# Hybrid trunk (S5, retention, HGRN2, gated MLP) on eight cores: places of the rotation's loads and angles, the first step's order, PSUM banks, GpSimd's and ScalarE's points, sample queries by twos

## The chip, the cores and the metric

One Trainium2 chip, all 8 cores, one launch. Each core works on one of the 8 prompts (2048 tokens) and on 16 of the 128 sample sequences (4 tokens each, 64 in all). No data passes between cores. The metric is the device time of the slowest core in microseconds, the median of the runs.

## The reference, cut to what matters

```python
for layer in range(2):
    h = rmsnorm(x, norm_mix[layer])
    if layer == 0:      # ab: S5 beside retention
        u, q, k, v, g = split(h @ w_in_ab)
        y_s5 = gelu(s5(u)); y_s5 *= sigmoid(y_s5 @ glu_w + glu_b)
        q, k = rotary(q, pos), rotary(k, pos)
        y_ret = silu(g) * norm(retention(q, k, v))       # 4 heads, 128x128 state
        y = concat(y_s5, y_ret) @ w_out_ab
    else:               # c: HGRN2, 8 heads, 128x128 state
        y = hgrn(...) @ w_out_c
    x = x + y
    h = rmsnorm(x, norm_ffn[layer])
    g = causal_conv3(h @ w_gate)
    x = x + (silu(g) * (h @ w_up)) @ w_down
```

The rotary tables are the sine and cosine of position times frequency. S5 is a diagonal complex recurrence with 64 states in each of 32 groups; its tables (powers, products with B and C) are worked out from the parameters at the start.

## The kernel before

The prompt is cut into four steps of 512 tokens (`s` = 0..3); step 1 (`SMP`) also carries the 64 sample tokens (width 576, in two spans of 288). The mixers run as (ab,0), (ab,1), (c,0), (c,1), (ab,2), (ab,3), (c,2), (c,3); the MLP of an earlier mixer's output is merged with the next mixer, so that (ab,0) runs alone, (ab,1) with MLP (0,0), (c,0) with (1,0), (ab,2) with (1,1), and so on. `program_order()` writes one list of points, `ORDER`; every engine's program walks that list and emits what it has to do at each point, so the place of a point is the place in all five queues. `merged()` spreads the MLP's pieces over the mixer's points in proportion to weights that stand beside the points. Each engine works strictly in its order; waits are on semaphores.

The points of an ab mixer (`ab_main`): `u`, `qk` projections; `col0`; for each tile t of 128 tokens `vg` (value and gate projections), `sc` (scores and transposed keys), `o` (output), `kv` (state), `yt` (VectorE's gating of the output), `ytr` (its transpose); S5's `sv` (input products, VectorE's rotation and scan, then GpSimd's output rotation `s5_out_pool`), `sy` (output products, VectorE's skip, ScalarE's Gelu); `last` (carry). In step 0 alone come `ye` (VectorE builds two tables, line 1024) and `tab` (TensorE's products K, line 1087, ScalarE's copies, and eight small DMAs into T). At `sy` 1 and `sy` 3, SyncE writes S5's output to DRAM (`unshuffle_sp`) and reads it back in another layout (y_in0). `glu` needs it. At `wait` in step 0 SyncE stores seven S5 tables to DRAM (line 1114).

`rope` of step s+1 loads the positions (`rope_sp`), VectorE works out the reduced angles (`rope_dve`, lines 1162 to 1135 of the helpers) and `sincos` has ScalarE take sine and cosine. In steps 0 and 2 both points of the next step stand behind `wait`, ahead of `glu`, and `glu_act` waits on them. Then come the squares of the next step's input (`xsq`, line 1948), their sums (`xss`, line 588), and the output projection (`out`, line 1834).

PSUM has eight banks; `point_products` gives each product its bank (P0, P1, X, Y, Z and three for the MLP), and `taken()` makes TensorE wait for the last reader of what the bank held.

In an MLP, point `G` f has TensorE make the gate product, and ScalarE its linear part (line 693, in step 1 with six copies around it); VectorE adds the other taps; `U` f has the up product, ScalarE's Silu (line 699), VectorE's product (line 735). The order is G f+1, U f.

The samples' states are streamed: unit i loads 256 KB of state, TensorE multiplies it by the queries (f32, 16 rows of output, line 1711 in ab, 2604 in c), makes the new part (lines 1715, 2608), VectorE updates and SyncE stores. 16 units in (ab,1), 32 in (c,1).

Of the kernel before, what the change touches and what calls it, by code (L numbers as in the profile page):

```python
# [228 lines left out]
def ab_main(s):  # L229
# [3 lines left out]
    p += [(("col0",), 0 if s == 0 else 4), (("vg", 0), 2), (("sc", 0), 3)]  # L233
    for t in range(NT):
        if t + 1 < len(ret_tiles(s)):
            p += [(("vg", t + 1), 4)]
# [10 lines left out]
        if t < 2 and s == 0:
            p += [(("ye", t), 0)]
    if s == 0:
        p += [(("ytr", NT - 1), 1), (("sy", 0), 5), (("sy", 1), 5)]  # L250
    p += [(("sy", 2), 5)] + ([(("ytr", NT - 1), 1)] if s > 0 else []) + [(("last",), 0), (("sy", 3), 5)]
# [402 lines left out]

def mlp_act(K, s, l, kind, *a):
# [6 lines left out]
    if kind == "G":  # L662
        f, = a
        cw2 = CL["convw"][0] + (l * 3 + 2) * FT
        cbo = CL["convb"][0] + l * FT
        gb, cb = F.gb[f % 2], F.cb[f % 2]
        if f == 0 and mlp_before(s, l) is None:
            K.act.wait_ge(S["x_ss"], 1, last(1))
        elif f == 0:
            K.act.wait_ge(S["f_ss"], *mlp_before(s, l), last(mlp_before(s, l)[0]))  # L670
        if s == SMP:
            if f >= 2:
                K.act.wait_ge(S["f_conv"], s, l, f - 2, end)
            K.act.wait_ge(S["f_tap"], 0, l, f, 0)
            nc.scalar.copy(out=gb[:, 0:2], in_=K.tails[:, l, :, f]).then_inc(S["f_ext"]("halo", l, f), 1)
            K.act.wait_ge(K.D["conv0_in"], l)
            nc.scalar.copy(out=F.ext[f % 2][:, :, 0:2], in_=F.bufT[:, f, :].rearrange("p (s j) -> p s j", j=2)).then_inc(S["f_ext"]("in", l, f), 1)
        for ci, (c0, n) in enumerate(spans(s)):
            n1 = min(n, SEGT - c0)
            b = bank(K, (gate(s), s, l, f, ci))  # L680
            K.act.wait_ge(S["f_gate"], s, l, f, ci)
            if s == SMP:
                nc.scalar.copy(out=gb[:, 2 + c0:2 + c0 + n1], in_=b[:, 0:n1]).then_inc(S["f_lin"]("copy", s, l, f, ci), 1)
            if n1 < n:
                nc.scalar.copy(out=F.ext[f % 2][:, :, 2:6], in_=b[:, n1:n].rearrange("p (s t) -> p s t", t=4)).then_inc(S["f_ext"](l, f), 1)
                K.act.wait_ge(S["f_ext"], "in", l, f)
                nc.scalar.copy(out=F.bufT[:, f, :].rearrange("p (s j) -> p s j", j=2), in_=b[:, n1:n].rearrange("p (s t) -> p s t", t=4)[:, :, 2:4]).then_inc(
                    S["f_ext"]("out", l, f), 1)
                K.act.wait_ge(S["f_ext"], "halo", l, f)
                nc.scalar.copy(out=K.tails[:, l, :, f], in_=b[:, n1 - 2:n1]).then_inc(S["f_ext"]("tails", l, f), 1)  # L690
            if f >= 2 and ci == 0:
                K.act.wait_ge(S["f_act"], s, l, f - 2, end)
            nc.scalar.activation(out=cb[:, c0:c0 + n], in_=b[:, 0:n], func=AF.Identity, bias=K.consts[:, cbo + f:cbo + f + 1],  # L693
                                 scale=K.consts[:, cw2 + f:cw2 + f + 1]).then_inc(S["f_lin"](s, l, f, ci), 1)
# [1006 lines left out]
def rets_unit_pe(K, i):  # L1701
# [9 lines left out]
    mm(bank(K, ("rq", "r", h))[32 * a:32 * a + 16, :], lhsT=L.qs32[:, h, 16 * a:16 * a + 16], rhs=flat(L.s0[i % R_SLOTS]), start=True, stop=True).then_inc(  # L1711
# [1563 lines left out]
```

## Time and profile before

| | |
|---|---|
| median of 3 runs | 2376.21 us (2375.98 to 2376.4) |
| the profiled execution's own time | 2367.2 us |
| its span (core 6, the slowest) | 2365.7 us |
| spans of the cores | 2347.2 to 2365.7 us |
| TensorE busy, mean granted clock | 1827.3 us (77%), 0.903 |
| VectorE, ScalarE, GpSimd busy | 1332.5, 985.6, 471.9 us |
| DMA | 283.8 MB, 120 GB/s |

Times in rows are microseconds from the span's start. "Idle before" in brackets is the engine's idle time ahead of an instruction and what ended it. SPq and POOLq stand for the issue of DMAs by SyncE and GpSimd.

### The profile page before, as it was taken

The numbers are of one execution on the slowest core, as the hardware profiler recorded it, in microseconds if no ns is written. First come the engines' busy times: TensorE is split into PE (matmuls) and PEld (weight loads), VectorE is DVE, ScalarE is ACT, GpSimd is POOL, SyncE is SP. The second block draws the span as 40 slices with busy tenths as digits, with TensorE's granted clock in tenths as the row PEclk, the third lists the DMA queues.
The fourth block names the chain that finished last, engine by engine and source line by source line (L and its number), as shares of the span: only waits on it lengthen the run. The fifth ranks groups of instructions, "written<-read, shape, count | busy, mean of one in ns | idle before, by whom it ended". The sixth has DMA issues, their size and how long they took to land.

```text
span 2365.7 us, 34951 instructions; the slowest of 8 cores (2347.2 to 2365.7 us)
## 1 busy us (share of the span) xinstructions
PE 1827.3 (77%) x10438; PEld 926.4 (39%) x10596; DVE 1332.5 (56%) x3180; ACT 985.6 (42%) x1890; POOL 471.9 (20%) x709
## 2 busy tenths in 40 slices
PE   5431888579898878777887866876698889888997
PEld 1220444225555644332254544333343334333343
DVE  7861555445545544455576573755556574556554
ACT  3331443225565653413355454432453455454422
POOL 2130012121212112233310220112112221222110
PEclk9755889799899989988999998998999999999999
DMA  7236535777565655577778646956576767675585
GB/s 147 62 50 145 92 68 91 150 164 133 101 112 97 106 101 90 88 162 170 169 151 204 110 80 134 185 102 115 107 130 103 129 104 125 107 129 99 121 147 120
DMA packets 161318, 283.83 MB, mean 120 GB/s; under 512 B 44000, under 2 KB 99424, under 8 KB 159584
## 3 DMA queue, kind: packets, MB, share of 16 engines
q0 software_dynamic: 59328, 211.84, 54.1%
q1 hardware_dynamic: 101808, 69.74, 10.3%
q8 instruction: 92, 1.51, 0.3%
q14 instruction: 90, 0.74, 0.1%
HBM read 461.04 MB, written 31.72 MB: 208 GB/s over the span
## 4 chain that ended last, share of the span: by engine, by line
PE 44%; DVE 20%; ACT 14%; issue 12%; DMA 8%; SPq 1%; DVEq 1%; POOL 0%; ACTq 0%; POOLq 0%; another core or an unknown queue 0%
PE ps L636 13%; PE ps L649 10%; PE ps L2309 6%; PE ps L1834 4%; PE ps L2321 2%; ACT arena L693 2%; DMA arena<-wgu 2%; DVE arena L735 2%; PE ps L1888 1%; DVE arena L783 1%; PE ps L1506 1%; DMA arena<-pos 1%; ACT L699 1%; DVE arena L1259 1%; DMA y_scr<-arena 1%
## 5 line engine op out<-in xcount | busy, mean ns | idle before, releaser
L636 PE MATMUL ps<-arena 128*128 128x512 bf16 (+1 forms) x3454 | 716.0, 357 | 91.0 <-DVE arena L735 46.2
L636 PEld LDWEIGHTS ps<-arena 128*128 128x128 bf16 x3520 | 341.2, 101 | 388.1 <-issue 151.9
L649 PE MATMUL ps<-arena 128*128 128x512 bf16 (+1 forms) x1732 | 339.6, 350 | 29.8 <-DVE arena L735 12.2
L693 ACT ACTIVATE arena<-ps,consts_sb 128x512 f32<-128x512 f32 (+1 forms) x220 | 156.6, 712 | 446.9 <-PE ps L636 327.0
L2309 PE MATMUL ps<-arena 128*128 128x512 bf16 (+1 forms) x943 | 207.0, 370 | 77.8 <-ACT arena L2757 33.3
L649 PEld LDWEIGHTS ps<-arena 128*128 128x128 bf16 x1760 | 170.9, 100 | 173.8 <-issue 46.3
L735 DVE TENSOR_TENSOR arena<-arena,ps 128x512 bf16<-128x512 f32 (+1 forms) x220 | 126.9, 589 | 162.2 <-ACT arena L699 125.1
L783 DVE SCALAR_TENSOR_TENSOR arena<-ps,consts_sb,arena 128x511 f32<-128x511 f32 x132 | 98.7, 748 | 195.2 <-ACT arena L693 195.0
L559 POOL DMA_DIRECT2D arena<-wgu x176 | 97.0, 552 | 555.9 <-PE ps L636 363.6
L746 DVE TENSOR_TENSOR x<-x,ps 128x512 f32<-128x512 f32 (+1 forms) x160 | 93.7, 592 | 156.3 <-PE ps L649 153.1
L2309 PEld LDWEIGHTS ps<-arena 128*128 128x128 bf16 x960 | 97.0, 104 | 175.6 <-issue 109.1
L1888 PE MATMUL ps<-arena 128*128 128x512 bf16 (+1 forms) x471 | 107.1, 379 | 32.5 <-DVE arena L2036 24.3
L699 ACT ACTIVATE arena<-arena 128x512 f32<-128x512 f32 (+1 forms) x176 | 112.8, 641 | 21.3 <-DVE arena L773 15.4
L1834 PE MATMUL ps<-arena 128*128 128x512 bf16 (+1 forms) x631 | 117.0, 345 | 4.6 <-ACT arena L598 4.1
L559 POOL DMA_DIRECT2D arena<-wd x96 | 52.8, 550 | 297.9 <-PE ps L636 214.9
L2484 DVE SCALAR_TENSOR_TENSOR Shg<-Shg,arena,ps 128x128 f32<-128x128 f32 x256 | 71.6, 342 | 58.8 <-PE ps L2472 53.5
L791 DVE SCALAR_TENSOR_TENSOR arena<-ps,consts_sb,arena 128x510 f32<-128x510 f32 x132 | 98.7, 747 | 5.0 <-DVE arena L783 0.5
L706 ACT ACTIVATE arena<-x 128x512 bf16<-128x512 f32 (+1 forms) x80 | 44.0, 554 | 136.9 <-DVE x L746 136.7
L588 PE MATMUL ps<-arena,mean 128*128 128x512 bf16 (+1 forms) x197 | 46.2, 360 | 63.4 <-ACT arena L1948 56.4
L606 DVE SCALAR_TENSOR_TENSOR arena<-x,consts_sb,arena 128x512 bf16<-128x512 f32 (+1 forms) x144 | 84.8, 642 | 16.8 <-ACT arena L598 16.8
L1834 PEld LDWEIGHTS ps<-arena 128*128 128x128 bf16 x640 | 62.6, 99 | 58.1 <-issue 9.0
L1888 PEld LDWEIGHTS ps<-arena 128*128 128x128 bf16 x480 | 48.5, 105 | 87.8 <-issue 58.5
(252 smaller groups left out, 2554.2 us busy)
## 6 DMA issues: line engine op xcount, KB each, us to landing
arena<-wgu POOLq DMA_DIRECT2D x176, 512.0 KB, 6.6
arena<-wd POOLq DMA_DIRECT2D x80, 512.0 KB, 6.7
arena<-wc POOLq DMA_DIRECT2D x64, 512.0 KB, 6.6
arena<-wab POOLq DMA_DIRECT2D x40, 512.0 KB, 7.9
arena<-wo POOLq DMA_DIRECT2D x32, 512.0 KB, 7.6
x<-xp SPq DMA_DIRECT2D x8, 1024.0 KB, 14.0
arena<-hg SPq DMA_DIRECT2D x32, 256.0 KB, 6.4
hg_s<-arena SPq DMA_DIRECT2D x32, 256.0 KB, 4.9
```

What stands on the lines that cost most here:

```text
L559: K.nc.gpsimd.dma_start(out=K.f_ring[n % F_RING][:, 0:words], in_=src).then_inc(K.D["f_in%d" % (n % F_RING)](s, l, kind, i), 16)
L636: ins = mm(bank(K, use)[:, 0:n], lhsT=w[:, 0 if kind == "G" else 1, k, :], rhs=F.hF[:, k, c0:c0 + n], start=k == 0, stop=k == KT - 1)
L649: ins = mm(bank(K, use)[:, 0:n], lhsT=w, rhs=F.actT[:, j, c0:c0 + n], start=j == 0, stop=j == FH - 1)
L693: nc.scalar.activation(out=cb[:, c0:c0 + n], in_=b[:, 0:n], func=AF.Identity, bias=K.consts[:, cbo + f:cbo + f + 1], scale=K.consts[:, cw2 ...
L699: nc.scalar.activation(out=cb[:, 0:width(s)], in_=cb[:, 0:width(s)], func=AF.Silu).then_inc(S["f_silu"](s, l, f), 1)
L735: v.tensor_tensor(out=F.actT[:, f % FH, c0:c0 + n], in0=F.cb[f % 2][:, c0:c0 + n], in1=bank(K, ("fu", s, l, f, ci))[:, 0:n], op=ALU.mult). ...
L746: v.tensor_tensor(out=xv, in0=xv, in1=bank(K, ("fd", s, l, half, mo, ci))[:, 0:n], op=ALU.add).then_inc(S["f_x"](s, l, half, mo, ci), 1)
L783: v.scalar_tensor_tensor(out=cb[:, 1:SEGT], in0=b[:, 0:SEGT - 1], scalar=w1, in1=cb[:, 1:SEGT], op0=M, op1=A).then_inc(S["f_tap"]("one", s ...
L791: v.scalar_tensor_tensor(out=cb[:, 2:SEGT], in0=b[:, 0:SEGT - 2], scalar=w0, in1=cb[:, 2:SEGT], op0=M, op1=A).then_inc(S["f_conv"](*(("two ...
L1834: ins = K.nc.tensor.matmul(bank(K, use)[:, 0:n], lhsT=w[:, mo % 2, k, :], rhs=K.L.yT[:, k, c0:c0 + n], start=k == 0, stop=k == KT - 1)
L1888: ins = K.nc.tensor.matmul(bank(K, use)[:, 0:n], lhsT=w[:, j % 2, k, :], rhs=L.hT[:, k, c0:c0 + n], start=k == 0, stop=k == KT - 1)
L2309: ins = K.nc.tensor.matmul(bank(K, use)[:, 0:n], lhsT=w[:, i % 2, k, :], rhs=L.hT[:, k, c0:c0 + n], start=k == 0, stop=k == KT - 1)
```

## The change

- `rope` and `sincos` of steps 1 and 3 move behind `glu`; their loads are issued by SyncE at `last` of step 0 and at `sy` 3 of step 2, ahead of the write of S5's output. `glu_act` no longer waits for the cosine; VectorE's `h` 0 of steps 1 and 3 does. The scratch of the angles moves into the space of the normed input, so `rope_dve` waits for the last Gelu.
- Step 0 gets an order of its own, `ab_first()`.
- In steps 1 to 3, `yt` stands ahead of `sv`, and GpSimd's S5 output has a point of its own, `sb`, behind `sv`. The weight of `s5s` goes from 4 to 14.
- The transposed keys go to bank P0 instead of X.
- In step 1 ScalarE's work for gate f+1 (`gate_act`, the old body in a function) stands behind Silu f, at `U` f, where it stood at `G` f+1.
- The sample queries of units i and i+1 are issued together at the even unit, after both states have landed.

```diff
@@ ab_main
+    if s == 0:
+        return p + [(x, 1) for x in ab_first()]
...
-        p += [(("sv", t), 6), (("yt", t), 2)]
+        p += [(("yt", t), 2), (("sv", t), 5), (("sb", t), 1)]
...
-        p += [(("s5s",), 4)] + ru[0:3] + [(("s5y",), 4)] + ru[3:] + [(("rend",), 8), (("ytr", NT), 4)]
+        p += [(("s5s",), 14)] + ru[0:3] + [(("s5y",), 4)] + ru[3:] + [(("rend",), 8), (("ytr", NT), 4)]
+def ab_first():
+    def step(t):
+        return [("sv", t), ("sb", t)]
+    p = [("col0",), ("vg", 0), ("sc", 0), ("ye", 0), ("ye", 1), ("tab",), ("vg", 1), ("o", 0), ("kv", 0), ("sc", 1), ("yt", 0)]
+    p += step(0) + [("ytr", 0), ("vg", 2)] + step(1) + [("o", 1), ("kv", 1)] + step(2) + [("yt", 1), ("vg", 3)] + step(3) + [("sc", 2)]
+    p += [("sy", 0), ("sy", 1), ("ytr", 1), ("sy", 2), ("last",), ("sy", 3), ("o", 2), ("kv", 2), ("sc", 3), ("yt", 2), ("ytr", 2)]
+    return p + [("o", 3), ("kv", 3), ("yt", 3), ("ytr", 3), ("wait",), ("glu", 0)]
@@ program_order
             if stage == "ab" and s in (0, 2):
-                at = [x for x, _ in main].index(m(("wait",)))
-                main[at + 1:at + 1] = [(("M", "ab", s + 1, (kind,)), 0) for kind in ("rope", "sincos")]
+                main += [(("M", "ab", s + 1, (kind,)), 0) for kind in ("rope", "sincos")]
@@ point_products
-        out += [(("asc", s, a[0]), Y), (("ktr", s, a[0]), X)]
+        out += [(("asc", s, a[0]), Y), (("ktr", s, a[0]), P0)]
@@ mlp_act
+    if kind == "G" and (s != SMP or a[0] % FH == 0):
+        gate_act(K, s, l, *a)
     if kind == "U":
         ...
+        if s == SMP and (f + 1) % FH != 0:
+            gate_act(K, s, l, f + 1)
@@ rope_dve
+    if s != 2 and s > 0:
+        K.dve.wait_ge(K.S["s_gelu"], s - 1, NT - 1, 1)
@@ rets_unit_pe (hgs_unit_pe in the same way)
-    K.pe.wait_ge(K.D["s0_in%d" % (i % R_SLOTS)], "r", i)
...
+    if i % 2 == 0:
+        for n in (i, i + 1):
+            K.pe.wait_ge(K.D["s0_in%d" % (n % R_SLOTS)], "r", n)
+        for n in (i, i + 1):
+            b = n % 4
+            mm(bank(K, ("rq", "r", h))[32 * b:32 * b + 16, :], ...)
@@ glu_act
-    if s in (0, 2):
-        K.act.wait_ge(S["cos"], "rope", s + 1)
@@ ab_dve, kind == "h"
+        if k == 0 and s in (1, 3):
+            K.dve.wait_ge(S["cos"], "rope", s)
@@ ab_pool
-    if kind == "sv":
+    if kind == "sb":
         s5_out_pool(K, s, *a)
@@ ab_sp
-    if kind == "rope" and s != 2:
-        rope_sp(K, s)
+    if kind == "last" and s == 0:
+        rope_sp(K, 1)
+    if kind == "sy" and a[0] == NT - 1 and s == 2:
+        rope_sp(K, 3)
```

## Rows read from the trace of the kernel before

**Rows 1.** The page's head and the chain that ended last (start, us, what)
```profile
PE 1827.3 (77%) x10438; PEld 926.4 (39%) x10596; DVE 1332.5 (56%) x3180; ACT 985.6 (42%) x1890; POOL 471.9 (20%) x709
...
191.85 30.95 DMA arena<-pos
```

**Rows 2.** Timeline between the first and second step (start, us, engine, line)
```profile
190.22 5.62 PE L1791 MATMUL ps<-arena 128*128 128x512 bf16 x16 [13.71 <-DMA arena<-y_scr]
...
196.39 0.54 POOL L552 DMA_DIRECT2D arena<-wo  x1 [3.15 <-PE ps L1791]
222.89 0.43 DVE L1162 TENSOR_SCALAR arena<-arena 128x512 f32<-128x512 f32 x1 [44.05 <-DMA arena<-pos]
...
230.91 0.68 ACT L1142 ACTIVATE arena<-arena 128x576 f32<-128x576 f32 x1
...
233.79 3.95 DVE L1823 TENSOR_TENSOR arena<-arena 128x512 bf16<-128x512 bf16 x4 [2.98 <-ACT arena L1808]
235.30 5.44 ACT L1948 ACTIVATE arena<-x 128x288 bf16<-128x288 f32 x16
...
244.80 15.81 PE L1834 MATMUL ps<-arena 128*128 128x512 bf16 x62 [1.94 <-ACT arena L598]
```

**Rows 3.** DMA issues from 180 to 260 us (KB each, us to landing)
```profile
arena<-wo POOLq DMA_DIRECT2D x1, 512.0 KB, 29.4
```

**Rows 4.** Busy time of the engines in a stretch of the first step
```profile
99.40:178.90 79.50, 29.55 (x326) 19.67 (x328) 54.78 (x149) 25.92 (x62) 28.09 (x36) 0.59 0.26 38
```

**Rows 5.** Timeline of the first step, one engine at a time
```profile
107.59 10.40 DVE L1024 TENSOR_TENSOR arena<-arena 128x1152 f32<-128x1152 f32 x6
...
120.84 4.29 PE L1506 MATMUL ps<-arena 128*128 128x512 bf16 x15 [0.33 <-issue]
...
148.32 1.41 PE L1087 MATMUL ps<-arena 64*16 64x128 bf16 x16 [0.78 <-DVE Sret L1614]
...
154.22 1.49 PE L1087 MATMUL ps<-arena 64*16 64x128 bf16 x16 [0.33 <-ACT arena L1096]
...
161.88 0.32 POOL L1306 COPY arena<-arena 128x4 f32<-128x4 f32 x2 [12.68 <-DVE arena L1291]
...
166.12 0.72 POOL L1313 TENSOR_TENSOR arena<-arena 128x256 bf16<-128x256 f32 x1
```

**Rows 6.** Timeline between the third and fourth step
```profile
1443.82 0.43 DVE L1162 TENSOR_SCALAR arena<-arena 128x512 f32<-128x512 f32 x1 [4.60 <-DMA arena<-cpos]
...
1449.48 0.43 DVE L1135 TENSOR_SCALAR arena<-arena 128x512 f32<-128x512 f32 x1
...
1461.29 5.55 PE L649 MATMUL ps<-arena 128*128 128x288 bf16 x33 [9.46 <-DVE x L746]
...
1472.72 7.50 PE L1834 MATMUL ps<-arena 128*128 128x512 bf16 x34 [2.19 <-ACT arena L598]
```

**Rows 7.** TensorE's longest wait from 250 to 560 us (in total, times, longest)
```profile
PE ps L1711 <- DMA arena<-ret: 23.6, 4, 12.7
```

**Rows 8.** Timeline of TensorE: untiled, row-tiled, and one sample query
```profile
167.04 0.59 PE L1328 MATMUL ps<-arena 128*128 128x64 bf16 x8 [3.01 <-DMA arena<-arena]
167.55 0.61 PE L1336 MATMUL ps<-arena 64*128 64x64 bf16 x16
...
461.75 1.03 PE L1711 MATMUL ps<-arena 128*16 128x512 f32 x2
```

**Rows 9.** VectorE's waits from 565 to 1425 us
```profile
DVE arena L735 <- ACT arena L699: 78.9, 26, 17.5
```

**Rows 10.** Timeline of a close pair of gates in (ab,2)
```profile
1289.10 0.68 ACT L699 ACTIVATE arena<-arena 128x576 f32<-128x576 f32 x1
...
1293.19 0.68 ACT L699 ACTIVATE arena<-arena 128x576 f32<-128x576 f32 x1
```

**Rows 11.** The Silus of MLP (1,0), then of (1,1): count, duration, first and last start
```profile
L699 ACT ACTIVATE arena<-arena x22: 672/710/734, 608.8 to 792.2; 128x576 f32<-128x576 f32 x22
...
L699 ACT ACTIVATE arena<-arena x22: 676/683/745, 1221.3 to 1423.8; 128x576 f32<-128x576 f32 x22
```

More of the change, by code:

```diff
@@ L241, in ab_main @@
             p += [(("sc", t + 1), 4)]
-        if t >= 2 and s > 0:
+        if t >= 2:
             p += [(("sy", t - 2), 5)]
-        if t == NT - 1 and s == 0:
-            p += [(("tab",), 0)]
-        p += [(("sv", t), 6), (("yt", t), 2)]
[L247 to L251, printed above, removed]
+        p += [(("yt", t), 2), (("sv", t), 5), (("sb", t), 1)]
+    p += [(("sy", 2), 5), (("ytr", NT - 1), 1), (("last",), 0), (("sy", 3), 5)]
     if s == SMP:
         ru = [(("ru", i), 3) for i in range(NSS)]
-        p += [(("s5s",), 4)] + ru[0:3] + [(("s5y",), 4)] + ru[3:] + [(("rend",), 8), (("ytr", NT), 4)]
+        p += [(("s5s",), 14)] + ru[0:3] + [(("s5y",), 4)] + ru[3:] + [(("rend",), 8), (("ytr", NT), 4)]
     else:
@@ L652, in mlp_pe, with gate_act @@
         sums_pe(K, ("fss", s, l), s, F.sq, "f_sq", "f_ss")
+def gate_act(K, s, l, f):
+    nc, S, F = K.nc, K.S, K.F
+    end = last(s)
+    cw2 = CL["convw"][0] + (l * 3 + 2) * FT
+    cbo = CL["convb"][0] + l * FT
+    gb, cb = F.gb[f % 2], F.cb[f % 2]
+    if f == 0 and mlp_before(s, l) is None:
+        K.act.wait_ge(S["x_ss"], 1, last(1))
+    elif f == 0:
+        K.act.wait_ge(S["f_ss"], *mlp_before(s, l), last(mlp_before(s, l)[0]))
+    if s == SMP:
+        if f >= 2:
+            K.act.wait_ge(S["f_conv"], s, l, f - 2, end)
+        K.act.wait_ge(S["f_tap"], 0, l, f, 0)
+        nc.scalar.copy(out=gb[:, 0:2], in_=K.tails[:, l, :, f]).then_inc(S["f_ext"]("halo", l, f), 1)
+        K.act.wait_ge(K.D["conv0_in"], l)
+        nc.scalar.copy(out=F.ext[f % 2][:, :, 0:2], in_=F.bufT[:, f, :].rearrange("p (s j) -> p s j", j=2)).then_inc(S["f_ext"]("in", l, f), 1)
+    for ci, (c0, n) in enumerate(spans(s)):
+        n1 = min(n, SEGT - c0)
+        b = bank(K, (gate(s), s, l, f, ci))
+        K.act.wait_ge(S["f_gate"], s, l, f, ci)
+        if s == SMP:
+            nc.scalar.copy(out=gb[:, 2 + c0:2 + c0 + n1], in_=b[:, 0:n1]).then_inc(S["f_lin"]("copy", s, l, f, ci), 1)
+        if n1 < n:
+            nc.scalar.copy(out=F.ext[f % 2][:, :, 2:6], in_=b[:, n1:n].rearrange("p (s t) -> p s t", t=4)).then_inc(S["f_ext"](l, f), 1)
+            K.act.wait_ge(S["f_ext"], "in", l, f)
+            nc.scalar.copy(out=F.bufT[:, f, :].rearrange("p (s j) -> p s j", j=2), in_=b[:, n1:n].rearrange("p (s t) -> p s t", t=4)[:, :, 2:4]).then_inc(
+                S["f_ext"]("out", l, f), 1)
+            K.act.wait_ge(S["f_ext"], "halo", l, f)
+            nc.scalar.copy(out=K.tails[:, l, :, f], in_=b[:, n1 - 2:n1]).then_inc(S["f_ext"]("tails", l, f), 1)
+        if f >= 2 and ci == 0:
+            K.act.wait_ge(S["f_act"], s, l, f - 2, end)
+        nc.scalar.activation(out=cb[:, c0:c0 + n], in_=b[:, 0:n], func=AF.Identity, bias=K.consts[:, cbo + f:cbo + f + 1],
+                             scale=K.consts[:, cw2 + f:cw2 + f + 1]).then_inc(S["f_lin"](s, l, f, ci), 1)
 def mlp_act(K, s, l, kind, *a):
@@ L661, in mlp_act @@
         root_act(K, ("fss", s, l), s, F.rs0, "f_ss", "f_rs")
[L662 to L694, printed above, removed]
+    if kind == "G" and (s != SMP or a[0] % FH == 0):
+        gate_act(K, s, l, *a)
     if kind == "U":
@@ L1145, in rope_sp @@
 def rope_sp(K, s):
+    L = K.layouts["ab", s]
     if s == 1:
@@ L1707, in rets_unit_pe @@
         K.pe.wait_ge(S["r_kd"], SMP, NT)
[L1708 removed]
     if a == 0:
         taken(K, ("rq", "r", h))
[L1711 to L1712 removed]
+    if i % 2 == 0:
[3 more added lines that the diff above has]
+            b = n % 4
+            mm(bank(K, ("rq", "r", h))[32 * b:32 * b + 16, :], lhsT=L.qs32[:, h, 16 * b:16 * b + 16], rhs=flat(L.s0[n % R_SLOTS]), start=True,
+               stop=True).then_inc(S["r_o"](n), 1)
     K.pe.wait_ge(S["q_vm"], "r", i)
@@ L2600, in hgs_unit_pe @@
         hgs_first_pe(K, g)
-    K.pe.wait_ge(K.D["s0_in%d" % (u % HSLOTS)], "h", u)
     if a == 0:
         taken(K, ("hq", "h", u // 4))
-    mm(bank(K, ("hq", "h", u // 4))[32 * a:32 * a + 16, :], lhsT=L.qs32[g][:, i, 16 * a:16 * a + 16], rhs=flat(L.s0[u % HSLOTS]), start=True,
-       stop=True).then_inc(S["hs_o"](u), 1)
+    if u % 2 == 0:
+        for n in (u, u + 1):
+            K.pe.wait_ge(K.D["s0_in%d" % (n % HSLOTS)], "h", n)
+        for n in (u, u + 1):
+            b = n % 4
+            mm(bank(K, ("hq", "h", u // 4))[32 * b:32 * b + 16, :], lhsT=L.qs32[g][:, i, 16 * b:16 * b + 16], rhs=flat(L.s0[n % HSLOTS]), start=True,
+               stop=True).then_inc(S["hs_o"](n), 1)
     K.pe.wait_ge(S["q_vm"], "h", u)
```

9 lines of the change are left out of this document (4 added, 5 removed).

## The prediction, made before the changed kernel ran

> **What bounds the kernel now.** I read the page's head first. TensorE is busy for 1827.3 of 2365.7 us [rows 1], more than any other engine, so time is to be won where TensorE stands still. Then I read the chain of waits for its longest pieces that are not TensorE's. The longest of the whole program is one small load: the positions of the samples, 8 KB, issued at 191.85 and landed 30.95 us later [rows 1]. The timeline around it shows who hangs on it. The GLU's products end at 190.22 + 5.62 = 195.84, VectorE starts on the angles at 222.89 after 44 us of idleness, ScalarE ends the cosine at 231.59, the sigmoids and products of the GLU follow, then the sixteen squares from 235.30, and the output projection starts at 244.80 [rows 2]. TensorE does almost nothing from 196 to 245. The load is late because SyncE issues it behind the stores of the S5 tables; GpSimd's loads of the same time are slow too (a wo load issued at 196.39 lands 29.4 us later [rows 2, 3]). The first step before that is bound by VectorE and by what it waits for: 54.8 us busy of the 79.5 us between 99.4 and 178.9, with TensorE at 29.6 and its clock granted at 0.59 [rows 4].
>
> **The change, part by part.**
>
> *Rotation behind the GLU, step 0 to 1.* The positions are now issued at `last`, before the stores, so they have landed when they are wanted. If y_in0 lands where it did (190.2), the four products end at 195.8, ScalarE's sigmoids run 1.3 us behind each of them, VectorE's four products (3.95 for four, [rows 2]) end at about 197.5, three tiny ones at 198.0. VectorE then does the angles: 222.89 to 230.81, 7.9 us, so to 205.9; the cosine ends 0.8 later, at 206.7. Then come the squares, which stood at 235.30 [rows 2]. The squares start 235.3 - 206.7 = 28.6 us earlier, and nothing behind them changes, so `out` starts at 216.2. Not hidden any more are the angles: VectorE has them on the path between the GLU and the squares. What could be late next is the wo load of `out` 6 and 7, issued when the GLU's products end. It landed at 225.8 [rows 2, 3]; `out` 6 comes some 12 us after `out` 0, at 228, so it is covered by 2 to 3 us. If the cover goes, a few us are lost, not more.
>
> *Step 0's order.* This decides whether y_in0 lands where it did. VectorE's tables `ye` (2 x 10.4 us [rows 5]) now stand right behind tile 0's scores: from 99.4 to 120.4. TensorE waits for them at `tab`, and the K products need 148.32 to 155.71, 7.4 us [rows 5]; only then come `vg` 1, `o` 0 and `kv` 0. `vg` is 16 products: 4.3 us in the row [rows 5], up to 6.9 at the lower clock (16 x 0.43). So VectorE stands still from 120.4 to 133 or 136, some 14 us, where it used to work. From there I followed each engine: `kv` 0, `sc` 1, `yt` 0 to about 141; `sv` takes VectorE 4.3 us, GpSimd's part 161.88 to 166.84, 5.0 us [rows 5], and the scan of the next quarter waits for it; one quarter so takes about 6.5 us, and `vg` 2 adds 2 to 5 once. The fourth scan ends at 163.6 to 168.5, the four skips follow at 2.8 us each with the carry between, and the last skip ends between 175.7 and 180.7, where it ended at 178.84. The T table's DMAs, over which the skips waited before, are hidden by then. Five pieces of retention on VectorE (5.7 us: `kv` 2 and 3, `sc` 3, `yt` 2 and 3) go behind, into the 10.9 us in which S5's output goes to DRAM and back; the last transposed tile is ready at about 190. So the shift of y_in0 is -3 to +2; I take 0. What the order gains by hiding, it pays at `tab`. Sum of both parts: -28, bounds -33 and -16 (a delay of 12 where `vg` and GpSimd run at their slow values and retention's tail outlasts the round trip).
>
> *Step 2 to 3.* Here the load cost less. The GLU waited for the cosine behind the squares; TensorE stood for 9.46 us until 1461.29 behind VectorE, and `out` started at 1472.72 [rows 6]. Now the squares run during the load of S5's output, the sigmoids right after, and the MLP's remaining products end some 9.5 us earlier, at 1457.2. But the angles, 1443.82 to 1449.91 = 6.1 us [rows 6], now stand behind all of them on VectorE, and ScalarE's sine and cosine stand ahead of the roots: 1457.7 + 6.1 + 0.7 = 1464.5, and roots of 4.7 us give `out` at 1469.2. That is -3.5, bounds -9.5 (angles hidden) and 0.
>
> *Weight of `s5s`.* TensorE stands 23.6 us for sample states, 12.7 of it ahead of the first unit [rows 7]. Sixty MLP pieces lie over a weight of about 223; ten more put 2.6 pieces of 1.9 us behind `s5s`, into that gap: -4, bounds -5 and 0.
>
> *`yt` ahead of `sv`, keys to P0.* The keys of tile t+1 no longer wait for VectorE's state, but for ScalarE's copies: behind tile 0 that is a gain, from tile 1 on ScalarE's copy of the transposed output stands behind its copy of the same state, so it is 1.2 us worse. Outputs of the next tile find their bank free sooner. I take -2, bounds -8 and +4.
>
> *Queries by twos.* One query takes 1.03 us on TensorE [rows 8]; there are 24 pairs. Both write 16 rows in different quarters of the array's columns. Side by side and of the same 64 columns, eight untiled products take 0.59 us and sixteen row-tiled ones 0.61 [rows 8]: tiled neighbours overlap. No row shows it for f32 queries. If only the second pass of one and the first of the next overlap, a pair saves 0.5 us of TensorE, 12 in all; bounds 0 and 25. Against it: the odd unit's state must land one unit sooner, and where two units adjoin, the query that lay between the two new parts is gone and the second waits up to 1 us longer for its bank. About half of it is on the path: -3, bounds -12 and +6. The Trainium skill, "TensorEngine Tiling (Array Packing)", section Key Properties, says that different tiles execute weight loads and products in parallel, and that a change of the tiling mode drains the engine; the products behind the pair are of another mode. By its full parallelism alone the 24 pairs would give 25 us of TensorE and not 12; this trace agrees for the 64-row tiles above.
>
> *Gate behind Silu in step 1's MLPs.* This is the part that can hurt. Up product f, second span, takes the bank of gate f+1's first span, so TensorE now waits for Silu f plus ScalarE's first copies and linear part. From one Silu to the next the chain is then 0.7 (Silu) + 1.5 (ScalarE) + 1.4 (TensorE) + 0.5 and 3.4 (VectorE) + gaps = about 8 us. Before, two Silus could follow at 1289.10 and 1293.19 [rows 10]. I took the starts of the 44 Silus of both MLPs [rows 11]: 23 of the 42 gaps inside them are under 8 us, together by 54 us. For it: Silu is no longer behind the next gate; VectorE waited 78.9 us in 26 waits for it [rows 9]. Long gaps lie beside short ones and absorb most. I take +5, bounds -20 and +54.
>
> Sum: -28 - 3.5 - 4 - 2 - 3 + 5 = -35.5. The profiled execution took 2367.2 (span 2365.7), so its like would take 2332; the median of the runs lies 9 above it, so the forecast is 2341.
>
> **Rivals.** (1) *Silu earlier is the gain, not the cost*: VectorE's waits of 78.9 us [rows 9] shrink by a quarter and TensorE's behind them; the gate term is -15 in place of +5, time 2321. Against it stand the bank and the short gaps. (2) *The first step is late*: VectorE's 14 us behind `tab` are followed by more, y_in0 lands 12 us later, the first term is -16, time 2353. For it: each leg of the path is in order behind TensorE at a low clock [rows 4]. (3) *Slower than before: the gate's chain sets TensorE's pace.* Place: between U f and G f+2 in (c,0) and (ab,2). Price 54 us where no long gap absorbs any: 2341 - 5 + 54 = 2390. It decides from 40 us on, that is three quarters of those gaps unabsorbed. Against it: the mean gap is 8.7 and 9.6 us in the two MLPs [rows 11]. (4) *The change of queries does what tiling allows in full*: 25 us less on TensorE, all on the path but for 6, -19 in place of -3: 2325. Against it: about ten units wait for GpSimd or VectorE, not for TensorE.
>
> **How the numbers follow.** Forecast 0.66, with 2328 to 2352 as its own range; rival 1 0.12, rival 2 0.12, rival 3 0.06, rival 4 0.04. The range 2322 to 2360 leaves out rival 3, half of rival 1 and the tails, under 0.2. 0.2% (4.8 us) is about what a measurement can tell from no change. All but rival 3 are faster; of it 0.04 is slower and 0.02 falls within: faster 0.94, same 0.02, slower 0.04.
>
> **What would show it.** Positions landed before the last Gelu; sigmoids within 2 us of the GLU's products; `out` of step 0 starting near 216, 26 us behind y_in0; VectorE idle for about 14 us before `kv` 0 of step 0; `out` of step 2 some 26 us behind y_in0 there, against 30; the first sample unit's wait at 8 to 9 us, not 12.7; line 636 of the sample MLPs waiting for line 693 where it waited for line 735. I am wrong if y_in0 moves by over 5 us, or if (c,0) or (ab,2) changes its length by over 10.

## The result: slower by 0.9%, and where the profile shows it

The changed kernel takes 2396.9 us (median of 5; before in the same session 2376.2). The ratio is 1.009, interval 1.007 to 1.011. The forecast was 2341 and faster. In some executions of most kernels the cores of half the chip or of all of it run some per cent longer at a lower granted clock; the ratios leave these out, and where they are many no median is given below.

The first thing to make is a ruler: on each core the time from the end of one mixer's output projection to the end of the next, median of the eight cores. (ab,0) is the first step and so on, in the order of the program; the two stages behind these, and the end, differ by under 2 us each from one kernel to another. A base in a label stands for gate_back_single_queries.

```
                           ratio to before   (ab,0) (ab,1)  (c,0)  (c,1) (ab,2) (ab,3)
before                           1           258.0  305.3  266.7  371.6  282.4  245.3
changed                    1.009  +-0.0018   228.2  316.9  284.1  377.8  306.2  241.4
gate_back                  0.9887 +-0.0035   228.3  318.2  266.2  377.6  284.7  241.5
single_queries             1.0073 +-0.0027   228.7  314.9  286.4  371.8  308.7  241.7
gate_back_single_queries   0.9862 +-0.0028   228.4  316.9  266.8  370.9  283.7  241.9
before_gate_only           1.0136 +-0.0033   258.3  305.9  286.6  371.8  298.4  248.2
gate_half_back             0.9918 +-0.0042   228.5  315.9  266.8  381.7  281.6  240.7
base_keys_on_x             0.9879 +-0.0056   230.5  310.4  266.0  371.6  281.9  241.1
base_s5s_weight_4          0.9880 +-0.0081   228.7  311.1  265.6  371.8  283.6  240.8
base_yt_behind_sv          0.9897 +-0.0038   228.3  318.8  266.3  371.7  279.6  245.2
first_step_old_order       0.9904 +-0.0039   234.1  312.1  266.3  371.4  283.7  239.8
single_wait_both           0.9898 +-0.0040   227.8  317.6  266.6  371.7  282.3  240.9
silu_wait_only             1.0108 +-0.0032   228.5  320.5  286.5  381.0  307.5  244.1
pairs_repeated                -              228.9  318.4  265.0  380.9  284.8  241.8
combined                   0.9842 +-0.0048   228.2  307.5  265.1  371.6  283.8  242.2
combined_pairs_behind      0.9894 +-0.0050   228.3  310.0  266.2  375.3  282.4  243.4
```

The gain between the first two steps came (-29.8). Four stages took it back and more: (ab,1) +11.6, (c,0) +17.4, (c,1) +6.2, (ab,2) +23.8. In most kernels the cores differ by 1 to 5 us in (ab,0), (c,0) and (c,1), but by 8 to 14 in (ab,1), by 3 to 9 in (ab,2) and by 3 to 17 in (ab,3), so small differences there carry less. In base_keys_on_x and combined two of the eight cores take 281 to 283 us for (c,0), where the others take 264 to 267.

The page of the changed kernel, its head and the first group of its fifth part, against [rows 1]:

```profile
PE 1848.1 (77%) x10596; PEld 933.3 (39%) x10596; DVE 1329.2 (56%) x3180; ACT 983.5 (41%) x1891; POOL 464.9 (19%) x709
...
L642 PE MATMUL ps<-arena 128*128 128x512 bf16 (+1 forms) x3520 | 753.8, 367 | 132.3 <-ACT arena L694 79.3
```

Line 642 (636 before) is the gate and up products. TensorE now stands 79.3 us ahead of them for ScalarE's linear part, line 694.

**The first step and the rotation**, timelines of SyncE, TensorE, VectorE and ScalarE in the changed kernel, against [rows 2]:

```profile
172.96 0.64 SPq L1167 DMA_DIRECT2D arena<-pos  x1
...
186.29 6.50 PE L1812 MATMUL ps<-arena 128*128 128x512 bf16 x16 [0.82 <-ACT arena L1674]
...
212.88 1.44 PE L1853 MATMUL ps<-arena 128*128 128x512 bf16 x3 [1.56 <-ACT arena L604]
```
```profile
130.58 0.88 DVE L1631 SCALAR_TENSOR_TENSOR Sret<-Sret,ps 128x128 f32<-128x128 f32 x4 [12.50 <-PE ps L1621]
...
171.50 1.62 DVE L1367 SCALAR_TENSOR_TENSOR arena<-arena,Dg,ps 128x64 f32<-128x64 bf16 x8 [0.24 <-DVE s5carry L1414]
...
195.18 0.43 DVE L1179 TENSOR_SCALAR arena<-arena 128x512 f32<-128x512 f32 x1
```
```profile
192.89 0.69 ACT L1827 ACTIVATE arena<-ps,consts_sb 128x512 f32<-128x512 f32 x1 [0.54 <-PE ps L1812]
...
203.19 0.68 ACT L1156 ACTIVATE arena<-arena 128x576 f32<-128x576 f32 x1
203.78 5.41 ACT L1967 ACTIVATE arena<-x 128x288 bf16<-128x288 f32 x16
```
```profile
arena<-pos SPq DMA_DIRECT2D x1, 8.0 KB, 4.9
```

The last fence is a DMA issue (KB, us to landing): the small load lands 4.9 us after its issue, not 30.95. Sigmoids follow the products at once, the squares start at 203.8 instead of 235.3, the projection at 212.9 instead of 244.8. VectorE does stand still ahead of `kv` 0, for 12.5 us. The last skip still ends at 173.1, 5.7 us sooner than before.

**The gate.** TensorE's waits in (c,0) and in (ab,2), changed kernel:

```profile
PE ps L642 <- ACT arena L694: 27.3, 11, 7.3
```
```profile
PE ps L642 <- ACT arena L694: 52.0, 19, 5.7
PE ps L642 <- DVE arena L749: 8.5, 4, 2.8
```

Before, the same stages of the same core had 9.2 us for line 735 in (c,0), and 29.4 for line 735 and 8.0 for line 693 in (ab,2):

```profile
PE ps L636 <- DVE arena L735: 9.2, 3, 5.7
```
```profile
PE ps L636 <- DVE arena L735: 29.4, 12, 4.2
...
PE ps L636 <- ACT arena L693: 8.0, 7, 3.3
```

All of TensorE's waits together grow from 35.6 to 48.9 us and from 65.4 to 81.6. The rest of the stages' growth is TensorE itself at work for longer, at a lower granted clock. These are the busy times of (ab,2), before and after: the stage's length, then TensorE's busy time, and third from the end the granted clock. TensorE is busy for 8.2 us more, at 0.91 in place of 0.93:

```profile
1204.10:1486.70 282.60, 216.57 (x1583) 143.56 (x1592) 170.92 (x454) 137.34 (x369) 46.14 (x81) 0.93 0.69 139
```
```profile
1212.30:1518.60 306.30, 224.74 (x1594) 146.50 (x1592) 169.99 (x454) 136.21 (x370) 45.64 (x81) 0.91 0.64 126
```

One such wait, from the timeline of the changed kernel:

```profile
1252.05 0.28 DVE L787 SCALAR_TENSOR_TENSOR arena<-arena,consts_sb 128x64 f32<-128x64 f32 x1
...
1256.77 1.14 PE L642 MATMUL ps<-arena 128*128 128x288 bf16 x8
...
1259.23 0.58 ACT L1992 COPY arena<-ps 64x512 f32<-64x512 f32 x1 [2.42 <-DVE arena L2063]
1259.84 0.58 ACT L1993 COPY arena<-ps 64x512 f32<-64x512 f32 x1
1260.44 0.68 ACT L711 ACTIVATE arena<-arena 128x576 f32<-128x576 f32 x1
...
1261.52 0.59 ACT L694 ACTIVATE arena<-ps,consts_sb 128x288 f32<-128x288 f32 x1
...
1262.26 2.08 PE L642 MATMUL ps<-arena 128*128 128x288 bf16 x8 [4.34 <-ACT arena L694]
```

The convolution of f ends at 1252.3, so Silu f could run then. It runs at 1260.4, because in ScalarE's queue it stands behind the mixer's copies, which wait for VectorE. The first span of up product f is done at 1257.9. The second wants the bank that holds gate f+1's first span, which ScalarE reads only behind that Silu. TensorE stands 4.34 us in its own order, with the mixer's products queued behind. This is the pattern of 20 of the 30 waits, 65.6 of the 79.3 us: there Silu runs 1.4 to 11.5 us after the end of its convolution, behind other work of ScalarE, which often waited for VectorE or TensorE itself. In the other 10, 13.7 us, Silu follows its convolution within 0.1 us, and what TensorE waits for is the chain itself. The kernel before, at a like place one gate earlier, has the linear part 3.9 us ahead of the Silu, and the up product follows without a wait:

```profile
1233.46 0.59 ACT L693 ACTIVATE arena<-ps,consts_sb 128x288 f32<-128x288 f32 x1
...
1235.88 2.12 PE L636 MATMUL ps<-arena 128*128 128x288 bf16 x16
...
1237.40 0.68 ACT L699 ACTIVATE arena<-arena 128x576 f32<-128x576 f32 x1
```

### The profile page after: what moved, and what is told of

Its sections match the earlier page's. It is cut to its first block, busy times and chain, and to the rows that moved or that the text cites. A ratio compares the mean times of both kernels' runs of the same rounds, so it can differ in the third digit from the quotient of the medians.

```text
span 2390.1 us, 35112 instructions; the slowest of 8 cores (2376.0 to 2390.1 us)
## 1 busy us (share of the span) xinstructions
PE 1848.1 (77%) x10596; PEld 933.3 (39%) x10596; DVE 1329.2 (56%) x3180; ACT 983.5 (41%) x1891; POOL 464.9 (19%) x709
## 4 chain that ended last, share of the span: by engine, by line
PE 46%; DVE 19%; ACT 14%; issue 12%; DMA 5%; POOL 1%; DVEq 1%; SPq 1%; ACTq 0%; POOLq 0%
PE ps L642 14%; PE ps L655 11%; PE ps L2332 6%; PE ps L1853 4%; PE ps L2344 2%; ACT arena L694 2%; PE ps L1523 2%; DMA arena<-wgu 2%; DVE arena L797 2%; ACT L711 1%; PE ps L1907 1%; DVE arena L749 1%; DVE arena L1276 1%; DVE arena L612 1%; DVE arena L2057 1%
## 5 line engine op out<-in xcount | busy, mean ns | idle before, releaser
L642 PE MATMUL ps<-arena 128*128 128x512 bf16 (+1 forms) x3520 | 753.8, 367 | 132.3 <-ACT arena L694 79.3
L655 PE MATMUL ps<-arena 128*128 128x512 bf16 (+1 forms) x1760 | 341.4, 350 | 18.0 <-DVE arena L749 8.4
L2332 PE MATMUL ps<-arena 128*128 128x512 bf16 (+1 forms) x960 | 204.2, 364 | 73.4 <-ACT arena L2784 33.0
L1907 PE MATMUL ps<-arena 128*128 128x512 bf16 (+1 forms) x480 | 108.7, 381 | 28.9 <-DVE arena L2057 21.5
L1853 PE MATMUL ps<-arena 128*128 128x512 bf16 (+1 forms) x640 | 118.8, 348 | 10.1 <-ACT arena L604 10.0
L1523 PE MATMUL ps<-arena 128*128 128x512 bf16 (+1 forms) x272 | 72.5, 427 | 22.5 <-DVE arena L2057 14.5
```

The source lines that it names most:

```text
L642: ins = mm(bank(K, use)[:, 0:n], lhsT=w[:, 0 if kind == "G" else 1, k, :], rhs=F.hF[:, k, c0:c0 + n], start=k == 0, stop=k == KT - 1)
L655: ins = mm(bank(K, use)[:, 0:n], lhsT=w, rhs=F.actT[:, j, c0:c0 + n], start=j == 0, stop=j == FH - 1)
L1523: ins = K.nc.tensor.matmul(bank(K, use)[0:rows, :], lhsT=L.hT[:, k, off:off + rows], rhs=w[:, k % 4, :], start=k == 0, stop=k == KT - 1)
L1853: ins = K.nc.tensor.matmul(bank(K, use)[:, 0:n], lhsT=w[:, mo % 2, k, :], rhs=K.L.yT[:, k, c0:c0 + n], start=k == 0, stop=k == KT - 1)
L1907: ins = K.nc.tensor.matmul(bank(K, use)[:, 0:n], lhsT=w[:, j % 2, k, :], rhs=L.hT[:, k, c0:c0 + n], start=k == 0, stop=k == KT - 1)
L2332: ins = K.nc.tensor.matmul(bank(K, use)[:, 0:n], lhsT=w[:, i % 2, k, :], rhs=L.hT[:, k, c0:c0 + n], start=k == 0, stop=k == KT - 1)
```

## The experiments

**gate_back.** ScalarE's order of before, nothing else:

```diff
-    if kind == "G" and (s != SMP or a[0] % FH == 0):
+    if kind == "G":
         gate_act(K, s, l, *a)
...
-        if s == SMP and (f + 1) % FH != 0:
-            gate_act(K, s, l, f + 1)
```

> The changed kernel with one part undone: in the MLPs of step 1 ScalarE works on gate f+1 ahead of Silu f again. Theory (the gate's new place is the loss): (c,0) and (ab,2), the two stages that hold those MLPs, go back from 284 and 306 us to 267 and 282, and the time falls from 2397 to about 2355. Rival (the two stages are longer because of what precedes them, the clock or the order of loads): both stay within 5 us of 284 and 306, and the time stays above 2385. The stages (ab,1) at 317 and (c,1) at 378 do not move by over 4 us either way.

2350.2 us. (c,0) -17.9, (ab,2) -21.5, the others where they were: the theory's numbers.

**before_gate_only.** The reverse edit in the kernel before.

> The kernel before with one part of the change alone: gate f+1 behind Silu f in the MLPs of step 1. Theory: (c,0) and (ab,2) grow by 17 and 24 us to 284 and 306, time 2376 + 42 = 2418. Rival (the gate hurts only together with other parts, such as the later start of the stages): under +10 us, time under 2386.

2409.1 us, ratio 1.0136: (c,0) +19.9, (ab,2) +16.0, no other stage over 3. It needs no other part of the change. (ab,2) stays 8 us under the 24 that were expected, though, and the time 9 under: beside the change's other parts the gate costs more there, 21.5 us by gate_back.

**gate_half_back.** `gate_act` in two calls: halo copies and first span at the gate's point, second span behind Silu.

```diff
-def gate_act(K, s, l, f):
+def gate_act(K, s, l, f, do):
...
     for ci, (c0, n) in enumerate(spans(s)):
+        if ci not in do:
+            continue
...
-            gate_act(K, s, l, f + 1)
+            gate_act(K, s, l, f + 1, (1,))
```

> The changed kernel, where ScalarE takes the first span of gate f+1 (with the halo copies) ahead of Silu f again, and only the second span stays behind it. Theory (the bank: U f's second span takes the bank that holds G f+1's first span, and TensorE stands until ScalarE has read it): the bank comes free early, (c,0) and (ab,2) fall from 284 and 306 to at most 271 and 289, time 2360 or less, and TensorE's waits for ScalarE's linear part (79 us over the program) nearly vanish. Rival (not the bank, but the loop between ScalarE and VectorE: Silu, copies and linear part, convolution): the second span's part still stands behind Silu, so over half of the loss stays, (c,0) at 276 or more, (ab,2) at 296 or more, time 2378 or more.

(c,0) 266.8 and (ab,2) 281.6: all of the loss is gone with the first span alone, so the later second span costs nothing. One expectation failed. The waits put down to the linear part fall only to half:

```profile
PE ps L642 <- ACT arena L696: 40.2, 19, 5.8
```

What counts is the sum. All of TensorE's waits in the two stages are 34 to 36 and 63 to 65 us here, as before the change (35 to 36 and 60 to 66); the linear part took over waits that VectorE's product ended before.

**silu_wait_only.** gate_back, with one wait added on TensorE, that nothing in the data asks for:

```diff
             taken(K, use)
+            if kind == "U" and s == SMP and ci == 1 and (f + 1) % FH != 0:
+                K.pe.wait_ge(S["f_silu"], s, l, f)
```

> The kernel gate_back (gate f+1 ahead of Silu f, 2350 us, (c,0) 266, (ab,2) 285), where TensorE alone gets a new wait: the second span of up product f in step 1's MLPs waits for Silu f, though nothing of its operands needs it. Theory (the loss is TensorE standing in its own order behind the Silu of the same f): (c,0) and (ab,2) grow to at least 278 and 297, time 2374 or more, though ScalarE and VectorE work in the faster kernel's order. It may stay some us under the full loss, since the changed kernel waits for ScalarE's copies and linear part besides. Rival (the loss is ScalarE's and VectorE's order): both stay within 5 us, time under 2358.

2401.5 us: (c,0) 286.5, (ab,2) 307.5. ScalarE and VectorE work in the fast order, and the whole loss is there. TensorE now stands for Silu itself, line 713:

```profile
PE ps L644 <- ACT arena L713: 73.4, 33, 8.7
```

All its waits in the two stages are 51 to 52 and 75 to 79 us, as in the changed kernel (48 to 49 and 77 to 84). With gate_half_back this shows the cause from both sides: it is TensorE held until Silu f.

**single_queries**, and **gate_back_single_queries** with both undone:

```diff
+    K.pe.wait_ge(K.D["s0_in%d" % (u % HSLOTS)], "h", u)
     if a == 0:
         taken(K, ("hq", "h", u // 4))
-    if u % 2 == 0:
-        for n in (u, u + 1):
...
+    mm(bank(K, ("hq", "h", u // 4))[32 * a:32 * a + 16, :], lhsT=L.qs32[g][:, i, 16 * a:16 * a + 16], rhs=flat(L.s0[u % HSLOTS]), start=True,
+       stop=True).then_inc(S["hs_o"](u), 1)
```

> The changed kernel with the queries of the sample units issued one by one again, in both mixers. Theory (pairs save TensorE's time but take away the query that lay between two new parts): (c,1) goes back from 378 to 372 and (ab,1) falls from 317 by 4 to 8 us; the time is 2397 - 12 = 2385. Rival (the pairs are a gain of 0.5 us each or more and something else made these stages longer): (c,1) and (ab,1) get longer by 4 to 10 us, time 2403 to 2409. (c,0) and (ab,2) stay at 284 and 306.

> The changed kernel with both undone: gate f+1 ahead of Silu f, queries one by one. If the two parts do not touch each other, the gains of each alone add: 2355 - 12 = 2343, which is near the forecast of 2341 without its gate term. If the loss of (ab,1) stems from the other bank of the keys or from the weight of s5s instead, (ab,1) stays at 317 and the time is 2349 to 2355.

(c,1) falls by 6.0 and by 6.7 us, (ab,1) by 2.0 and 1.3, less than its cores differ. The two undone together give 2342.8, where 2343 was expected: the parts add. But (ab,1) stays at 317, so the pairs are not what lengthened it. In the whole time the pairs' cost is not clear of the noise: the ratios with and without them, 1.009 and 1.0073, 0.9887 and 0.9862, lie within each other's intervals. It rests on (c,1), where the eight cores take 375 to 379 us with pairs in the changed kernel, and 371 to 372 without.

Why do pairs cost time? Not by their own work on TensorE. Four passes for two queries, in the changed kernel:

```profile
1089.43 1.04 PE L2631 MATMUL ps<-arena 128*16 128x512 f32 x4
```

Two took 1.03 before [rows 8], so a pair costs as much as one query. Its saving is lost in (c,1) in two ways. The first is waits; on one core, gate_back with pairs first, then with single queries (total, times, longest):

```profile
PE ps L2633 <- DVE arena L2668: 14.6, 11, 2.7
...
PE ps L2633 <- POOL arena L1690: 11.7, 4, 4.8
...
PE ps L2629 <- DVE arena L1703: 7.5, 6, 3.3
```
```profile
PE ps L2625 <- POOL arena L1690: 8.9, 3, 4.0
...
PE ps L2625 <- DVE arena L2660: 6.3, 8, 1.9
...
PE ps L2621 <- DVE arena L1703: 5.3, 6, 2.2
```

33.8 us against 20.5: of the 16.5 us that sixteen pairs save, 13.3 come back as waits of the new parts and queries. That alone would leave a gain of 3. The second is the clock. These are the whole stages of that core, with pairs and with single queries:

```profile
815.68:1189.75 374.07, 287.27 (x1516) 137.93 (x1515) 191.35 (x459) 132.05 (x212) 92.54 (x120) 0.89 0.64 127
```
```profile
806.91:1177.64 370.73, 297.26 (x1516) 138.05 (x1515) 191.38 (x459) 132.13 (x212) 92.57 (x120) 0.91 0.65 129
```

TensorE is busy for 10.0 us less, not 16.5, at a granted clock of 0.89 in place of 0.91; on the other cores with pairs it is 0.88 to 0.89. So this core's stage is 3.3 us longer with pairs; by the medians it is 6.7, with 15 us more of waits and 9 less at work.

**single_wait_both.** Single queries, but the even unit waits for both states:

```diff
     K.pe.wait_ge(K.D["s0_in%d" % (u % HSLOTS)], "h", u)
+    if u % 2 == 0:
+        K.pe.wait_ge(K.D["s0_in%d" % ((u + 1) % HSLOTS)], "h", u + 1)
```

> The kernel with gate ahead and single queries (2343 us; (c,1) 371 to 372), where the even sample unit of (c,1) also waits for the odd unit's state, as a pair must; the queries stay single and lie where they lay. If the pairs cost 6 us in (c,1) because both states must have landed, (c,1) goes to 376 to 378. If they cost it because no query lies between two new parts any more, which share one bank, (c,1) stays at 371 to 373.

371.7: the states are not it.

**pairs_repeated.** gate_back, with the pair in (c,1) issued twice, so TensorE works the saved time away again.

> The kernel gate_back with pairs ((c,1) 374 to 378), where the pair of queries of a sample unit in (c,1) is issued twice into the same rows, so that TensorE spends on two queries about the 2.1 us that single ones take. If the pairs lose because TensorE runs ahead into waits and is then granted a lower clock (0.77 to 0.84 between 240 and 320 us into the stage, with single queries 0.86 to 0.97), the wasted work brings (c,1) back to 371 to 373 and the clock there to 0.86 or more. If they lose by what stands next to each other (two new parts), (c,1) stays at 376 or more, or grows.

The granted clock (the third figure from the end) in the 80 us from 240 us into the stage comes back by more than half; gate_back, then pairs_repeated, then single queries:

```profile
1056.00:1136.00 80.00, 55.88 (x234) 20.22 (x233) 45.22 (x131) 21.55 (x32) 23.65 (x27) 0.81 0.71 164
```
```profile
1049.00:1129.00 80.00, 58.85 (x262) 20.43 (x258) 44.93 (x129) 19.12 (x30) 23.49 (x26) 0.87 0.69 153
```
```profile
1047.00:1127.00 80.00, 61.63 (x252) 20.80 (x251) 48.30 (x140) 23.78 (x35) 27.13 (x30) 0.91 0.75 171
```

Over the whole stage it comes back to the 0.91 of single queries, and so does TensorE's busy time:

```profile
808.88:1189.64 380.76, 298.17 (x1580) 140.72 (x1579) 191.50 (x459) 132.35 (x212) 92.74 (x120) 0.91 0.62 125
```

(c,1) is at 380.9 all the same. So the lower clock takes part of the saving, but it does not make the waits, and giving it back by repeated work gains nothing: with the clock and the busy time of single queries, most of the pairs' waits remain (82.5 us in the whole stage on this core, 86.8 in gate_back, 73.3 with single queries). With the same work, queries that stand one by one between the new parts give 371, in front of two new parts 381.

**combined_pairs_behind** (run on the combined kernel below): the pair behind the even unit's new part, between the two.

> The combined kernel, now with queries by twos again, but the pair stands behind the even unit's new part instead of ahead of it, so it lies between the two new parts. If the missing filler is what the pairs cost, this keeps their 1 us each without the loss: (c,1) at 366 to 372 and (ab,1) no longer than in the combined kernel, time 0 to 8 us below it. If the pairs lose by something else (states, GpSimd's copies of v), (c,1) is at 375 or more.

375.3, the value that was expected if the pairs lose by something else. The new parts and queries wait for 31.8 us on the same core, where it was 33.8 with the pair in front and 20.5 with single queries: the even new part now comes too early for GpSimd's copy of v (16.4 us in 8 waits, from 8.9 in 3 with single queries). So a filler between the two new parts takes back hardly any of the waits. The missing query is thus not shown to be what the pairs lose by; how the loss divides between VectorE's update and GpSimd's copies stays open.

**Three small parts undone one at a time**, on gate_back_single_queries: keys on bank X, the weight of `s5s` at 4, `yt` behind `sv` and `sb`.

```diff
-        out += [(("asc", s, a[0]), Y), (("ktr", s, a[0]), P0)]
+        out += [(("asc", s, a[0]), Y), (("ktr", s, a[0]), X)]
```
```diff
-        p += [(("s5s",), 14)] + ru[0:3] + [(("s5y",), 4)] + ru[3:] + [(("rend",), 8), (("ytr", NT), 4)]
+        p += [(("s5s",), 4)] + ru[0:3] + [(("s5y",), 4)] + ru[3:] + [(("rend",), 8), (("ytr", NT), 4)]
```

> The kernel with gate f+1 ahead of Silu f and single queries (2343 us; (ab,1) 317, (ab,0) 228), and now the transposed keys on bank X again instead of P0. Theory (on P0 the keys wait for ScalarE's copy of the transposed output, 9.7 us in three waits in step 1): (ab,1) falls by 3 to 6 us, (ab,2) by up to 3, (ab,0) grows by 0 to 2, time 2335 to 2340. Rival (that wait is taken back later, at the wait for the sample states): (ab,1) stays within 2 us of 317.

> The same kernel (gate ahead, single queries, 2343 us), and now the weight of s5s 4 instead of 14. If the ten more are what lengthened (ab,1) (pieces taken from the end of the stage, where TensorE now waits 6.7 us for VectorE at the last transpose instead of 1.8), (ab,1) falls by 3 to 8 us. If the weight brought the 4 us that were forecast, (ab,1) grows by 3 to 5. Nothing else moves, as it stands in that stage alone.

> The same kernel (gate ahead, single queries, 2343 us), and now yt behind sv and sb again in the steps from 1 on. If the place of yt delays the scans and so s5s (183 to 187 us into (ab,1), before 177 to 181), (ab,1) falls by 3 to 6 us and (ab,2), (ab,3) by 0 to 3. If it is a gain as forecast, they grow by 1 to 4.

Keys: (ab,1) -6.5, (ab,0) +2.1. Weight: (ab,1) -5.8. `yt`: -4.1 in (ab,2), +3.3 in (ab,3), +1.9 in (ab,1), nothing in sum, and each within what the cores differ. The cores' ranges in (ab,1) overlap (309 to 320 in the base, 303 to 313 and 303 to 316 here), so neither of the first two is sure by itself; both together, below, are surer. The waits say where each lies. TensorE in (ab,1) on one core, the base first, then with weight 4:

```profile
PE ps L1726 <- DMA arena<-ret: 17.5, 3, 9.8
PE ps L1551 <- ACT arena L1672: 10.2, 3, 6.3
...
PE ps L1774 <- DVE arena L1703: 5.9, 1, 5.9
```
```profile
PE ps L1726 <- DMA arena<-ret: 19.8, 4, 13.8
...
PE ps L1551 <- ACT arena L1672: 5.9, 2, 5.3
```

The first unit's wait for its state, the longest of line 1726, is 9.8 us with weight 14 and 13.8 with 4: it does shrink by the 4 us of the forecast. Line 1774 is the last transpose of the sample rows, at the stage's end: the pieces that now run ahead of the first unit are missing there, and its wait is no longer among the seven longest with weight 4. In 26 us near the stage's end TensorE is busy for 18.7 us in the base, and for 25.8 with weight 4 (the figure behind the length):

```profile
491.00:517.00 26.00, 18.70 (x77) 7.33 (x77) 10.06 (x20) 9.77 (x21) 1.12 (x2) 0.87 0.46 88
```
```profile
494.00:520.00 26.00, 25.78 (x145) 12.65 (x144) 11.90 (x23) 14.52 (x29) 3.69 (x7) 0.99 0.62 102
```

**first_step_old_order.** The same base with step 0 in its old order, rotation in the new places.

> The kernel with gate ahead and single queries (2343 us), with the rotation's loads and angles in their new places, but step 0 in its old order (retention tile by tile, the tables ye behind the first two tiles, S5's second half at the end). The forecast took the new order at 0 (it gains at the skips what it pays at the products of tab): then the output projection of (ab,0) starts at 212 to 216 and the time stays within 4 us of 2343. If the new order is a gain of its own, the projection starts later by it, 3 to 8 us; if the positions' early load is late there, more.

The projection starts at 218.5, not 212.3 (medians of the cores). So of the first stage's 29.8 us, 6 are the order's, where I had taken the order at nothing; of the other 24, some 2 are the keys' bank's by base_keys_on_x, and 22 the rotation's. The GLU began at 189.2 before, begins at 192.1 with the old order and the rotation's new place, and at 186.6 with the new order. (ab,1) is 4.8 shorter here, within its spread.

**combined.** Gate, queries and weight as before the change, keys on X from step 1 on and on P0 in step 0.

```diff
-        out += [(("asc", s, a[0]), Y), (("ktr", s, a[0]), P0)]
+        out += [(("asc", s, a[0]), Y), (("ktr", s, a[0]), P0 if s == 0 else X)]
```

> The changed kernel with what the runs so far speak against undone together: gate f+1 ahead of Silu f, queries one by one, s5s at weight 4, and the transposed keys on bank X from step 1 on (on P0 in step 0 alone). What is left of the change is the rotation's new place, the first step's order and the other small reorderings. If the parts add: (ab,0) 228, (ab,1) 305 to 308, (c,0) 266, (c,1) 372, (ab,2) 282, time 2331 to 2337, which beats both kernels, ratio to before 0.981 to 0.984. Rival (keys and weight took back the same 6 us of (ab,1)): (ab,1) at 310 and the time at 2336 to 2340.

2332.7 us, ratio 0.984 (0.980 to 0.989), faster than both kernels. From the 0.986 of gate_back_single_queries the whole time can't tell it. (ab,1) is 307.5 (298 to 311 over the cores), 9.4 us under the base, where keys and weight alone gave 12.3: they add for the most part. The weight alone had already cut the keys' wait of line 1551, from 10.2 to 5.9.

## Why the prediction was wrong

The step that failed is the gate's: "Long gaps lie beside short ones and absorb most. I take +5". It measured +36 to +45 in (c,0) and (ab,2) together: 39.4 by gate_back, 35.9 by before_gate_only, 44.6 between single_queries and gate_back_single_queries. The forecast's own sign of being wrong, a change of (c,0) or (ab,2) by over 10 us, came with +17.4 and +23.8. Two faults in the step. First, I priced a chain from Silu to Silu, as engine durations, at about 8 us and asked how many gaps were shorter. In the changed kernel Silus do follow each other in 5.6 us (the smallest distance of the 42), and the chain itself ends only 13.7 of the 79.3 us of waits. The cost lies mostly elsewhere: TensorE's wait ends with Silu f's place in ScalarE's queue, and that is behind other work of ScalarE, as the copies that wait for VectorE, whatever the mean gap is. Second, a long gap absorbs such a stall only if TensorE has work ahead of the blocked product, and in its order the mixer's products are behind it. "Absorb" should have been argued from what stands in TensorE's queue, not from the spread of the gaps.

Rival 3, given 0.06 and priced at 2390, had the place, the bank and the lines right. That 2390 lies near 2396.9 is luck: its 54 us came from the same chain, where some 40 were measured, and the three small terms that it took as gains of 9 us cost about 17. They are the rest of the miss: of the 56 us between 2341 and 2396.9 the gate's step is about 35, and the weight, the keys' bank with `yt`, and the queries, all three forecast with the wrong sign, are some 27 by their single runs, which is a little more than is left.

Point by point, the rest:

- *Rotation behind the GLU, with step 0's order*: forecast -28, measured -29.8 with the keys' bank and about -27.7 without it. The sum was right, its division not: some 22 for the rotation and 6 for the order, where I had 28 and 0. The wait of 14 us ahead of `kv` 0 was 12.5. But the scans ended sooner than I followed them, and the GLU began 3.9 us earlier on this core.
- *Step 2 to 3*: forecast -3.5. With `yt` put back, (ab,2) is 279.6 against 282.4, so -2.8, near the forecast but within what the cores of the kernel before differ (277 to 285). In the changed kernel the projection starts 30.7 us behind the GLU (1472.2 to 1503.0), as before, since the gate delays the MLP's products there; with gate_back it is 25.5 (median of the cores), where 26 was forecast.
- *Weight of `s5s`*: forecast -4, measured about +6. The first unit's wait did shrink by 4 (13.8 to 9.8). I looked at the gap where pieces are added, not at the one where they are then missing.
- *`yt` and the keys' bank*: forecast -2, measured about +4.5. `yt` is 0 in sum; the keys waited 10.2 us for ScalarE's copies, where they had waited 7.4 for VectorE's state, and cost (ab,1) 6.5 for 2.1 gained in step 0. I had named this direction and taken it as 1.2 us worse.
- *Queries by twos*: forecast -3, measured +6 in (c,1) and 0 to 2 in (ab,1). TensorE's saving was larger than I took, 1.03 us a pair: the full parallelism of the Trainium skill, "TensorEngine Tiling (Array Packing)", section Key Properties, is what the row shows. But it came back as waits, 13.3 us on one core, and 6.5 of the 16.5 went to a lower granted clock. I had held two new parts without a query between against it; combined_pairs_behind, with the pair between them, still has 31.8 us of these waits, so that is not shown to be the cause.

Measured terms: -27.7 - 2.8 + 6 + 4.5 + 7 + 40 = +27; the stages' sum grew by 25.2, the median by 20.7.

## What to carry to other kernels

When an instruction moves on one engine, ask which banks it frees, and who stands for them: the price is the wait of the engine that comes next in the bank's order, up to the moved instruction's new place in its queue, and it is hidden only by work that stands ahead of the blocked instruction; splitting the moved block, with the bank's reader left early, gave back all of the lost time here. Work moved into one gap leaves another, and time saved on an engine counts only where that engine's next instruction does not wait for another's.

## What the runs showed of the hardware

Two f32 products of 16 rows in different column tiles overlap fully: 1.04 us for two, 1.03 for one, and in both cases the next product starts 0.97 us behind their start. A load of 8 KB took 30.95 us from issue to landing behind the stores of the tables [rows 1], and 4.9 us ahead of them. TensorE's granted clock was lower where it stood more: 0.81 in the stretch of (c,1) where the pairs let it wait (55.9 of 80 us busy), 0.87 with the repeated products (58.9), 0.91 with single queries (61.6). Giving the clock back by repeated work did not shorten the stage: 380.9 us, against 377.6 with the pairs alone.
